# Attention and the scan placed between the blocks of the two projections of a hybrid decoder layer

**Profile.** One profiled execution on the slowest core, in us unless ns is written; L12 is line 12 of the kernel. 1 busy time (PEld: TensorE's weight loads), 2 busy tenths in 40 slices (PEclk: granted clock), 3 DMA queues, 4 the chain that ended last, 5 costly groups with the idle time before them and its releaser, 6 DMA issues.

```text
span 1500.3 us, 21216 instructions
## 1 busy us (share of the span) xinstructions
PE 1437.8 (96%) x7130; PEld 1198.5 (80%) x7130; DVE 1244.2 (83%) x1257; ACT 985.3 (66%) x905; POOL 156.2 (10%) x96
## 2 busy tenths in 40 slices
PE   6998879899999999999999999999999999999996
PEld 4696769778888888888888888888888888888884
DVE  5553863779999999999999889999999999999986
ACT  5122662457777777777777777777777777777773
POOL 0000210001111111111111111111111111111101
PEclk9998989889999999999999999999999999999998
DMA  7732004579999999999999999999999999999954
GB/s 274 206 137 100 1 3 139 197 288 356 376 377 374 373 373 374 371 375 373 372 368 372 374 373 371 374 378 377 366 370 376 369 378 370 371 372 375 370 215 142
DMA packets 74096, 468.80 MB, mean 312 GB/s; under 512 B 9157, under 2 KB 11622, under 8 KB 22854
## 3 DMA queue, kind: packets, MB, share of 16 engines
q1 hardware_dynamic: 64982, 435.24, 76.1%
q0 software_dynamic: 9072, 33.03, 8.3%
HBM read 443.60 MB, written 24.64 MB: 312 GB/s over the span
## 4 chain that ended last, share of the span: by engine, by line
PE 88%; DVE 5%; DMA 3%; ACT 2%; issue 1%; POOL 0%; DVEq 0%; SPq 0%; ACTq 0%; POOLq 0%
PE psum L993 24%; PE psum L994 23%; PE psum L999 23%; DMA band_dram<-band_rows 2%; PE psum L1008 2%; PE psum L1672 2%; PE psum L1030 2%; PE psum L1673 2%; PE psum L1674 2%; PE psum L1038 2%; PE psum L1019 2%; PE psum L1693 1%; PE psum L1694 1%; PE psum L1695 1%; DMA xe<-u_dram,slot_token 0%
## 5 line engine op out<-in xcount | busy, mean ns | idle before, releaser
L565 DVE TENSOR_TENSOR w_lo<-ring,w_hi 128x2048 fp32r<-128x2048 f32 x384 | 876.0, 2288 | 103.0 <-ACT w_hi L556 102.6
L556 ACT ACTIVATE w_hi<-ring 128x2048 fp32r<-128x2048 f32 x384 | 735.5, 1916 | 158.4 <-PE psum L999 143.8
L993 PE MATMUL psum<-w_hi,xe_hi 128*128 128x512 f32 x1024 | 410.3, 401 | 0.9 <-issue 0.9
L994 PE MATMUL psum<-w_hi,xe_lo 128*128 128x512 f32 x1024 | 401.9, 392 | 0.0
L999 PE MATMUL psum<-w_lo,xe_hi 128*128 128x512 f32 x1024 | 276.2, 392 | 0.2 <-DVE w_lo L565 0.2
L999 PEld LDWEIGHTS psum<-w_lo,xe_hi 128*128 128x128 f32 x1024 | 192.7, 188 | 42.7 <-DVE w_lo L565 0.6
L993 PEld LDWEIGHTS psum<-w_hi,xe_hi 128*128 128x128 f32 x1024 | 193.0, 189 | 41.6 <-issue 1.7
L994 PEld LDWEIGHTS psum<-w_hi,xe_lo 128*128 128x128 f32 x1024 | 193.1, 189 | 39.5
L993 PE MATMUL psum<-w_hi,hid_hi 128*128 128x512 f32 x512 | 205.7, 402 | 1.4 <-DVE hid_lo L833 1.4
L994 PE MATMUL psum<-w_hi,hid_lo 128*128 128x512 f32 x512 | 200.0, 391 | 0.0
L999 PE MATMUL psum<-w_lo,hid_hi 128*128 128x512 f32 x512 | 137.2, 390 | 0.0
(11 more groups left out here) (247 smaller groups left out, 1482.6 us busy)
## 6 DMA issues: line engine op xcount, KB each, us to landing
ring<-stream SPq DMA_DIRECT2D x399, 1024.0 KB, 7.3
acc_dram<-h SPq DMA_DIRECT2D x5, 512.0 KB, 5.0
h<-x SPq DMA_DIRECT2D x1, 2048.0 KB, 10.3
u_dram<-u SPq DMA_DIRECT2D x4, 512.0 KB, 2.8
fin<-acc_dram SPq DMA_DIRECT2D x4, 512.0 KB, 6.9
y<-fin SPq DMA_DIRECT2D x4, 512.0 KB, 2.6
band_dram<-band_rows SPq DMA_DIRECT2D x1, 1532.0 KB
bias<-band_dram SPq DMA_DIRECT2D x1, 1024.0 KB, 5.6
```

The lines of the kernel that those rows point to most:

```text
L556: nc.scalar.activation(w_hi[parts][:, :], ring[ringslot][:, :], ACT.Copy).then_inc(hi_done, 1)
L565: nc.vector.tensor_tensor(w_lo[parts][:, :], ring[ringslot][:, :], w_hi[parts][:, :].bitcast(F32), ALU.subtract).then_inc(lo_done, 1)
L993: MM(outs[n], xh[:, k0 + i, :], wh[:, i, cols], start=(first and i == 0), stop=False)
L994: MM(outs[n], xl[:, k0 + i, :], wh[:, i, cols], start=False, stop=False)
```

**Old kernel.**

| | before |
|---|---|
| median time | 1498.83 us (1497.05 to 1498.95, 3 runs) |
| the profiled execution: its own time | 1502.12 us |
| its span | 1500.3 us |
| granted TensorE clock, mean | 0.976 |
| TensorE busy | 1437.8 us (96%) |
| VectorE busy | 1244.2 us (83%) |
| ScalarE busy | 985.3 us (66%) |

**Task.**

```python
def reference(x, ...):
    u = rmsnorm(h, norm_mix_g[layer])
    proj = u @ w_in[layer]
    z, xbc, dt_raw = proj[..., :o1], proj[..., o1:o2], proj[..., o2:o3]
    q, k, v = proj[..., o3:o4], proj[..., o4:o5], proj[..., o5:]
    y_ssd = ssd_group(z, xbc, dt_raw, conv_w[layer], conv_b[layer], dt_bias[layer],
                      a_log[layer], d_skip[layer], ssd_norm_g[layer])
    y_attn = rmsnorm(swa_group(q, k, v, attn_sinks[layer], rel_bias), attn_norm_g[layer])
    h = h + jnp.concatenate([y_ssd, y_attn], axis=-1) @ w_out[layer]
    h = h + moe_ffn(rmsnorm(h, norm_ffn_g[layer]), w_router[layer], b_router[layer],
                    w1[layer], b1[layer], w2[layer], b2[layer])
    return rmsnorm(h, norm_final_g)
...
def swa_group(...):
    s = einsum(q, k) / 8 + bias, masked to the window
    m = max(max(s), sink); p = exp(s - m); p = p / (sum(p) + exp(sink - m)); o = p v
...
def ssd_group(...):
    xbc = silu(causal_depthwise_conv(xbc, conv_w, conv_b))
    # per chunk of 128 tokens: y = (C B^T * decay) xdt + exp(a_cum) C state + d_skip x
    # state = state * chunk_decay + B^T (decay_to_end * xdt)
    return rmsnorm(y * silu(z), norm_g)
```

**Change tried.** The stream's pieces come in the order k and v, q, convolved channels, z. The twelve blocks of the last six pieces become sixteen steps (a half piece of channels, or 128 tokens of z), and attention pairs stand between them. The output projection is split by its contraction: sixteen jobs of 128 tokens by 512 columns over half of the contraction, first the eight of the attention half, then the eight of the scan half; scan chunks stand between the jobs. Each job is added to h by VectorE. The softmax input is one fused operation for each head, the bias is turned by four TensorE products with a flipped identity in place of a replicated table in memory, v is made as channels and turned, and the convolution's buffers change. The ring has 5 slots ahead of the experts where it had 9. The four final loads share one semaphore, and the first final add waits for all of them.

```diff
+C_Q, C_XBC, C_Z = N_KV, N_KV + N_Q, N_KV + N_Q + N_XBC
 N_OUT = 4
 N_PRO = N_X + N_IN + N_OUT
 C_IN = N_X
 C_OUT = N_X + N_IN
-PRO_SLOTS = 9
+PRO_SLOTS = 5
+LOW_SLOTS = 9
...
+        ATTN_AT = {s: (s,) for s in range(9)}
+        ATTN_AT.update({9: (9, 10), 10: (11,), 11: (12, 13), 12: (14,), 13: (15,), 14: (), 15: ()})
+
+
+        HIGH_AT = {2: 6, 4: 7, 6: 8, 8: 9, 12: 10}
+
+
+        JOBS = [(0, t) for t in range(TT)] + [(1, t) for t in range(TT)] + \
+               [(2, 0), (2, 1), (2, 2), (3, 0), (3, 1), (3, 2), (2, 3), (3, 3)]
+        JOB_BANK = [j % 3 for j in range(11)] + [4, 5, 6, 3, 7]
...
-            pe.wait_ge(h_made, 2 * (N_OUT - 1))
-            turn(0, 0, 6)
-            turn(1, 0, 6)
-            pe.wait_ge(h_made, 2 * N_OUT)
-            turn(0, 6)
-            turn(1, 6)
+                ins.then_inc(h_t_ps, 1)
+
+            pe.wait_ge(h_made, 12)
+            turn(0)
+            job(15)
+            pe.wait_ge(h_made, 15)
+            turn(1)
+            pe.wait_ge(h_made, 16)
             turn(2)
             pe.wait_ge(wr_scaled, 1)
...
+                dve.wait_ge(acc_loaded, 16 * (TT + 1))
...
+                if N_X <= n < C_OUT:
+                    n = N_X + (n - N_X - (N_KV + N_Q)) % N_IN
+                if C_OUT <= n < N_PRO:
+                    i = n - C_OUT
+                    kh, c = 1 - i // 2, C_OUT + 2 * (i % 2)
+                    sp.dma_start(ring[slot][:, :].rearrange("p (c f) -> p c f", c=2),
+                                 stream[c:c + 2, :, 1024 * kh:1024 * kh + 1024]
+                                 .rearrange("c p f -> p c f")).then_inc(w_loaded[slot], 16)
+                else:
+                    sp.dma_start(ring[slot][:, :], stream[n, :, :]).then_inc(w_loaded[slot], 16)
...
+            for n in range(PRO_SLOTS, PRO_SLOTS + N_X + 2):
+                pro_chunk(n)
+            sp.wait_ge(band_made, 1)
+            sp.dma_start(band_dram[:, 0:FW], band_rows[:, 0:FW]).then_inc(band_stored, 16)
+            sp.wait_ge(band_stored, 16)
+            sp.dma_start(bias_flipped[:, :, :], bass.AP(band_dram, 0, [[1, P], [FW + 1, HEADS],
+                                                                       [1, 2 * P]])
+                         ).then_inc(band_stored, 16)
+            sp.wait_ge(dt_ps, 1)
+            sp.dma_start(incl[:, :], consts[:, main_w:main_w + P]).then_inc(incl_loaded, 16)
+            for n in range(PRO_SLOTS + N_X + 2, N_PRO):
+                pro_chunk(n)
+            for m in range(3):
+                sp.wait_ge(lo_done, 9 + m)
+                expert0_chunk(m)
...
-                V.scalar_tensor_tensor(scores[a % 2][:, :, lo:], s3[:, :, lo:], HD ** -0.5,
-                                       bias[:, j::4, lo:], ALU.mult, ALU.add).then_inc(sc_read, 1)
-                dve.wait_ge(sc_read, a + 1)
-                sl = slice(2 * a, 2 * a + 2)
-                step(V.tensor_reduce(smax[:, sl], scores[a % 2][:, :, lo:], AX.X, ALU.max))
-                step(V.tensor_tensor(smax[:, sl], smax[:, sl], v["sinks"][:, j::4], ALU.max))
-                step(V.tensor_tensor(sinkd[:, sl], v["sinks"][:, j::4], smax[:, sl], ALU.subtract))
-                V.tensor_scalar(nmax[:, sl], smax[:, sl], -1.0, None, ALU.mult).then_inc(nmax_made, 1)
+                for i in range(2):
+                    V.tensor_tensor_reduce(
+                        out=scores[a % 2][:, i, lo:], in0=bank[4 + i][:, lo:2 * P],
+                        in1=bias[:, 4 * i + j, lo:], scale=-1.0,
+                        scalar=neg_sinks[:, 4 * i + j:4 * i + j + 1], op0=ALU.add, op1=ALU.min,
+                        accum_out=nmax[:, 2 * a + i:2 * a + i + 1]).then_inc(nmax_made, 1)
...
+            for s in range(16):
+                if 1 <= s <= 8:
+                    conv(s - 1)
+                if s in HIGH_AT:
+                    low(HIGH_AT[s])
+                for a in ATTN_AT[s]:
+                    if a + 2 < 16:
+                        softmax_in(a + 2)
+                    if a:
+                        softmax_out(a - 1)
+                    if a % 4 == 2 and a > 4:
+                        attn_mean(a // 4 - 1)
+                if s == 14:
+                    softmax_out(15)
+                    attn_mean(3)
...
+            add(0)
+            for c in range(TT):
+                scan(c, 1)
+                add(2 * c + 1)
+                if c == 1:
+                    low(12)
+                if c == 3:
+                    low_of(dve, EXPERT_SLOT[0], LEAD + 1, LEAD % SPLITS)
+                if c:
+                    mean(c - 1)
+                scan(c, 2)
+                if c:
+                    smix_low(c - 1)
+                add(2 * c + 2)
+                scan(c, 3)
+            add(9)
+            mean(TT - 1)
+            add(10)
+            add(11)
+            smix_low(TT - 1)
+            add(12)
+            add(13)
+            dve.wait_ge(router_loaded, 80)
+            V.tensor_tensor(wr[:, :, :], wr[:, :, :], v["norm_ffn_g"].rearrange(
+                "p (k o) -> p k o", o=1).to_broadcast([P, DK, E]), ALU.mult
+                ).then_inc(wr_scaled, 1)
+            add(14)
+            add(15)
...
+            def dense(s):
+                if s < 2 * N_XBC:
+                    c, i = C_XBC + s // 2, s % 2
+                    if i == 0:
+                        pe.wait_ge(proj_evac, 2 * (c - 2) + 1)
+                        pe.wait_ge(lo_done, c + 1)
+                    ins = channels(c, bank[2 * (c % 2) + i][:, :], slice(P * i, P * i + P))
+                    ins.then_inc(chunk_used if i else xbc_half, 1)
+                else:
+                    c, t = C_Z + (s - 2 * N_XBC) // TT, s % TT
+                    if t == 0:
+                        pe.wait_ge(proj_evac, 2 * (c - 2) + 1)
+                        pe.wait_ge(lo_done, c + 1)
+                    w3h = w_hi[c % SPLITS][:, :].rearrange("p (k c) -> p k c", k=DK)
+                    w3l = w_lo[c % SPLITS][:, :].rearrange("p (k c) -> p k c", k=DK)
+                    ts = slice(P * t, P * t + P)
+                    dst = bank[2 * (c % 2) + t // 2][:, 256 * (t % 2):256 * (t % 2) + 256]
...
-                if N_XBC <= c < N_XBC + N_Z:
-                    for t in range(TT):
-                        ins = tokens(bank[b + t // 2][:, 256 * (t % 2):256 * (t % 2) + 256], t, w3h, w3l)
-                elif c == N_XBC + N_Z:
-                    channels(bank[b][:, :], slice(0, P))
-                    for t in range(TT):
-                        ins = tokens(bank[b + 1][:, P * t:P * t + P], t, w3h[:, :, P:2 * P],
-                                     w3l[:, :, P:2 * P])
-                else:
-                    channels(bank[b][:, :], slice(0, P))
-                    ins = channels(bank[b + 1][:, :], slice(P, 2 * P))
-                ins.then_inc(chunk_used, 1)
...
+                        ins = three(dst, xg_hi[:, k, ts], xg_lo[:, k, ts], w3h[:, k, :], w3l[:, k, :],
+                                    k == 0, k == DK - 1)
+                    if t == TT - 1:
+                        ins.then_inc(chunk_used, 1)
...
+                MM(bank[4 + i][:, :], flip[:, :],
+                   bias_flipped[:, 2 * i:2 * i + 2, :].rearrange("p h k -> p (h k)"),
+                   start=True, stop=True).then_inc(flip_ps, 1)
+            channels(2, bank[1][:, :], slice(P, 2 * P)).then_inc(chunk_used, 1)
...
+            def smix_turn(c):
+                pe.wait_ge(normed, c + 1)
+                if c:
+                    pe.wait_ge(smix_lo_done, c)
+                for k in range(4):
+                    ins = nc.tensor.transpose(bank[3][:, P * k:P * k + P], mix[:, c, P * k:P * k + P],
+                                              ident)
+                ins.then_inc(smix_ps, 1)
+
+            def job(j):
+                i, t = JOBS[j]
+                c = N_IN + i
+                if t == 0:
+                    pe.wait_ge(lo_done, c + 1)
+                if j == 0:
+                    pe.wait_ge(z_made, 8)
+                elif 3 <= j <= 10:
+                    pe.wait_ge(h_made, j - 2)
+                elif j == 11:
+                    pe.wait_ge(tok_made, 2 * TT)
+                elif j == 12:
+                    pe.wait_ge(m_made, 2 * TT)
+                elif j > 12:
+                    pe.wait_ge(y_read, TT)
+                if i >= 2:
+                    pe.wait_ge(smix_lo_done, t + 1)
+                xh, xl = (amix_hi, amix_lo) if i < 2 else (smix_hi, smix_lo)
+                w3h = w_hi[c % SPLITS][:, :].rearrange("p (n k c) -> p k n c", n=2, k=4)
+                w3l = w_lo[c % SPLITS][:, :].rearrange("p (n k c) -> p k n c", n=2, k=4)
+                ts = slice(P * t, P * t + P)
+                for k in range(4):
+                    if j == 0:
+                        pe.wait_ge(amix_lo_done, k + 1)
+                    ins = three(bank[JOB_BANK[j]][:, :].rearrange("p (n c) -> p n c", n=2),
```

(187 more changed lines are left out.)

633 lines of the change are left out of this document (294 added, 339 removed).

**After the run.** The edit hardly moved the run time (-0.41%).

| | before | after |
|---|---|---|
| median time | 1498.34 us (1493.26 to 1501.80, 20 runs) | 1491.55 us (1489.62 to 1502.08, 20 runs) |
| the profiled execution: its own time | 1502.12 us | 1495.79 us |
| its span | 1500.3 us | 1493.9 us |
| TensorE busy | 1437.8 us | 1432.2 us |
| VectorE busy | 1244.2 us | 1234.9 us |

The ratio of after to before is 0.9959, with a 95% interval of 0.9949 to 0.997. The change makes the kernel 6.8 us faster, where 31 us were forecast; the time lies above the forecast range of 1448 to 1485 us.

A forecast was written before the change was run, and what follows sets the result against it. Ahead of the experts, order was taken as the bound, not an engine's peak. A 188 us TensorE floor plus waits would end the output projection 30 to 35 us sooner, moving the experts up whole: 1467 us, range 1448 to 1485.

The forecast's parts named there:

- the floor of 188 us of TensorE work: Ahead of the experts: TensorE's input projection, attention and scan products, and output projection add up to 188 us where 260 stand.
- 102 us for the input projection: TensorE's input projection ahead of the experts, with v now made 512 wide, was put at 102 us.
- about 45 us for attention's and the scan's products: TensorE's attention and scan products ahead of the experts were put at about 45 us.
- 41 us for the output projection: TensorE's output projection, now 512 wide, was put at 41 us.
- 10 us of slip in the convolution steps: Eight convolution steps: VectorE needs about 6.5 us each, the same as TensorE's dense block and attention, so some 10 us slip.
- 8 us at the hand-over: Between last attention block and first output product: about 8 us of waiting for the norm and rounding.
- 4 us in each of four scan chunks: In each scan chunk: about 4 us of waiting, since the next chunk waits for state and y.
- 10 us at start and end: Waits of some 10 us at start and end, added to TensorE's floor ahead of the experts.
- 30 to 35: End of the output projection: about 30 to 35 us sooner than at 275 us.
- The experts moved up with the projections: Expert stage: unchanged, its products follow each other from TensorE, so it moves up whole.
- the 2 us allowed: Kernel's end: the first add, which followed the products directly, now waits for all final loads, losing up to 2 us.
- The strongest way to a slower kernel: In-order queues lock dense blocks to softmax and scan chains: 10 us per attention step, 22 per scan chunk, 1512 us; slower 0.06.

**Why the prediction was right in direction and wrong in size.**

**The main cause.** The forecast was 1467 us and the time is 1491.55 us, because TensorE's own work ahead of the experts is 222 us and not 188, so it had little idle time to fill. From its first product to the last one of the output projection it was busy for 236.4 of 259.7 us before and is busy for 232.3 of 253.7 us after. Its idle time went from 23.3 to 21.4 us. Stretches at the lower clock level cost an estimated 13.7 us before and 10.5 us after (busy time multiplied by 1 minus the granted clock, in steps of 1 us). The work at full clock stayed: 222.7 us and 221.8 us. The old loop already filled attention's waits with the scan's products and the reverse. The change filled the attention stage completely (97.4 of 98.5 us) and left the scan with 15.8 us of idle time, in place of the 14.2 us of the old loop and 4.7 us of waiting for the bias.

**The step that failed: the floor of 188 us of TensorE work.** It was added up from 102 us for the input projection, about 45 us for attention's and the scan's products and 41 us for the output projection. In the trace after the change it is 232.3 us.
- Attention and scan take about 60 us at full clock, 15 more than assumed. The attention stage is busy for 97.4 us, of which the projection's blocks take 68.2 us and attention's own products 29.2 us; 0.5 us stand ahead of it. The scan stage is busy for 60.1 us; its nine jobs take 2.72 us each at full clock and three of them 6.5 us more at the lower clock, which leaves about 29 us for the scan. Two us of turns for attention's output come on top.
- The input projection takes about 110 us, 8 more (its first products start every 0.43 us, which costs about 3 us). A 512-wide product starts every 0.227 us, where the forecast had 0.21 (the 136 products in 30 us that it cites give 0.22).
- The output projection takes about 45 us at full clock, 4 more.
- Other small products take about 8 us, 3 of them for the turning of the bias. The sum left them out.
- The lower clock costs 10.5 us. The sum left that out too.

The kernel before already said the first of these: in its loop TensorE was busy for 65.8 of 80 us at a granted clock of 0.88, which is about 58 us of work at full clock. The forecast set this aside in favour of a count of products at dense intervals. With it in the sum, 14 us of idle time and some 8 us of lower clock could go from the loop, and not 35 us.

**Runs that bear on it.** With attention's products issued twice in the kernel before, about 23 us of work at full clock were added, idle time ahead of the experts fell from 23.3 to 15.0 us and the time rose by 12 to 14 us: the old order absorbed 8 us. With the same edit in the changed kernel about 24 us were added, idle time fell from 21.4 to 19.4 us and the time rose by 19.3 us: almost nothing was absorbed, so its attention stage is bound by TensorE. (The profile's busy time rose by only 18.1 and 17.4 us, because the doubled kernels' executions had less of the lower clock.) Both times were expected higher, because the extra work had been taken as 35 us from sums of overlapping durations; a repeated product costs less than its own duration. The Trainium skill, page "TensorE: Matmul & The Clock Gate", section "Step-by-step: what each phase is for", says that the drain of one product overlaps the fill of the next, so that a stream costs less for each product than one alone. The trace agrees: the eight 64-wide value products take 0.28 us each by themselves and 1.03 us together.

**The waits: too large in the sum, but one of them real.** The forecast added 44 us of waits (10 us of slip in the convolution steps, 8 us at the hand-over, 4 us in each of four scan chunks, 10 us at start and end); TensorE is idle for 21.4 us. The hand-over from attention to the output projection was put at 8 us and is 7.5 us long, from the last value products to the first job, of which TensorE is busy for 4.9 us. About 4 us were put down for each scan chunk, and it is 15.8 / 4 = 4.0 us. That agreement is luck: the reason given, waiting for state and y, accounts for 6.9 of the 15.8 us, and 8.7 us are a wait that the forecast did not name. The 10 us of slip in the convolution steps did not come: TensorE is busy for 56.9 of 57 us there. Of the 10 us at start and end 2 came. These oversized waits hid about half of the undersized work: 188 + 44 + 14 gives 246 us for the end of the output projection, and it is 268 us. The forecast's sum also does not quite carry its number: 246 us is 28 us sooner than before, where it wrote 30 to 35.

**Where the scan's idle time comes from.** 8.7 us are three waits at the turn of a normalised chunk, which stands in TensorE's order ahead of a job that could run. After two of them the granted clock fell as well, and those two jobs took 4.4 and 5.0 us instead of 2.7. With the turn placed behind the job the kernel took 1483.99 us, 7.6 us less; idle time ahead of the experts went from 21.4 to 15.5 us and the stage ran at a granted clock of 1.00. Of that clock gain about 4 us belong to the two jobs; the rest, 2.5 us in the first job, is not the edit's, since that job waits 2.3 us in both traces. With the two weight splits taken out of the chain that leads to the turn it took 1486.52 us, 5.0 us less. Even so the forecast time is 17 us below the better of the two, so this wait is the smaller cause and the undersized work is the larger.

**What the two interleaves are worth.** With the jobs of the output projection apart from the scan the kernel took 1502.39 us, 10.8 us more. With attention apart from the input projection it took 1518.87 us, 27 us more (its faster executions 12 to 15 us more), with TensorE busy for 52.7 of 54.9 us but at a granted clock of 0.53 in the profiled execution. Both are slower than the kernel before (1497.89 us beside them). So the new interleaves do work, more by the clock than by filled waits, but they had first to make up for the one between attention and scan that they replace. The direction was right for that reason. What the cheaper softmax input, the bias without its 4.7 us of waiting and the new v are worth by themselves was not tested.

**The rest of the sum.** The experts moved up with the projections, as forecast: their first product starts 4.6 us earlier, with 1.8 us lost in the router's stretch (35.6 us after, 33.8 before). The last products end 7.6 us earlier. These 3 us more come within the expert stage, which the change leaves alone; why was not traced. The end of the kernel is 1.2 us longer, within the 2 us allowed, but not by the reason given: the first final add did not wait for the loads, and started 0.1 us after the last product. What lengthened it was not tested. The strongest way to a slower kernel, 10 us for each attention step and 22 us for each scan chunk, did not come; they take about 7 us in the convolution steps and 13 to 21 us for a scan chunk.

**What to carry to other kernels.**

Before moving work into waits, subtract TensorE's busy time from the length of the stretch: that idle time, plus what the lower clock costs in the busy time, plus the work that the change removes, is the most that a new order can bring. Here it was 23 us, 14 us and 1 us. Of the first only 2 us came and of the second 3 us, since a new order of the same work breaks an old interleave as it makes a new one. Then look in each engine's order for a short product that waits on a long chain while a ready dense block stands behind it, and swap the two.

**What was not expected of the hardware.**

Attention alone ran for 55 us at a granted clock of 0.53 although TensorE was busy for 52.7 us of it; the products before it, in a full stretch of 256-wide ones, had 1.00. The same pair of heads took 3.9 us there and 2.1 us between dense blocks. Ten executions of that one kernel lay in two groups some 15 us apart, with mean clocks of 0.973 to 0.976 and of 0.959 to 0.964.

The clock is a term of its own here, and not a fixed one. The first job of the output projection stands behind the same wait of 2.3 us in the changed kernel and in the one with the turn moved; behind it the granted clock was 0.53 (170 to 175 us) in the one trace and 1.00 in the other, and the job took 5.2 and 2.8 us. With the turn moved, six executions lay in two groups 5 us apart. So a difference of a few us between two profiled executions can be clock alone, and busy times are compared after the lower clock's cost is taken off.
